# The modulation product as one-column matmuls instead of a VectorE accumulation

### Which function is being tuned?

```python
cond = silu(c)                                  # c: (1, 1024)
mod = cond @ w_mod[l] + b_mod[l]                # w_mod: (1024, 3072)
shift, scale, gate = split(mod, 3, -1)          # 1024 each
hn = rmsnorm(h, norm_g[l]) * (1.0 + scale) + shift      # (1024 tokens, 1024 channels)
u = hn @ w_in[l]                                # the large input projection
# u is split among four token mixers (RWKV-7, HGRN2, retention, RG-LRU),
# merged by sigmoid gates:
merged = sum(merge_gates[b] * (branches[b] @ w_branch[l, b]) for b in range(4))
h = h + gate * (merged @ w_out[l])
return rmsnorm(h, final_g)
```

### What was edited?

The eight `w_mod` blocks of a quarter are no longer accumulated on VectorE. TensorE multiplies each block, cut into four 128x128 pieces as weights, with one column of `cond`, and adds the eight blocks up in PSUM: 32 products of one column per quarter where there were four. The products of the next quarter are put between the products of this one, three, three and two blocks ahead of the steps `z` = 1, 2 and 3 of the quarter. A `w_mod` buffer is loaded again once TensorE has read it, not VectorE. The transposes use three pairs of banks instead of four, so that the modulation's bank is free from the start; the last transpose goes behind the first two blocks of quarter 0. On VectorE, the rounding of the first weights (`w4_hi[0]`, on ScalarE before) stands after the normalisation of tile 5, and `hn_low` of a quarter comes right after that quarter's `gains`. Most of the `warm` products go. In `first_products` the products with the low weights come in a loop of their own, after those with the high ones.

```diff
...
@@ -294,8 +292,6 @@
         def half_slots(s0, n):
             return [slot(s0 + i // 2)[:, HALF * (i % 2):HALF * (i % 2) + HALF] for i in range(n)]
 
-        acc = half_slots(0, 2) + half_slots(24, 2)
-        ones_column = st(3072, 1)
         w_mod = half_slots(2, 8)
         hn_f32 = [st(HALF * i, HALF) for i in range(4)]
         scratch = st(2048, T)
@@ -456,7 +452,7 @@
                 sp.dma_start(w4_raw[q], src).then_inc(s_w_landed[q % 2], 16)
                 for k in range(KT):
                     if q:
-                        sp.wait_ge(s_mod_acc, KT * (q - 1) + k + 1)
+                        sp.wait_ge(s_mod_read, KT * (q - 1) + k + 1)
                     src = w_mod_d[0, k * P:(k + 1) * P, 0:2 * D].rearrange("p (g c) -> p g c", g=2)
                     sp.dma_start(w_mod[k].rearrange("p (g c) -> p g c", g=2),
                                  src[:, :, q * 2 * P:(q + 1) * 2 * P]).then_inc(s_w_mod_landed[k], 16)
@@ -566,20 +562,20 @@
             def turn_x(i):
                 pe.wait_ge(s_xn_ready, i + 1)
                 for h in range(2):
-                    if i >= 4:
-                        pe.wait_ge((s_low_k_turned, s_high_k_turned)[h], i - 3)
+                    if i >= 3:
+                        pe.wait_ge((s_low_k_turned, s_high_k_turned)[h], i - 2)
                     for k4 in range(4):
                         k = 4 * h + k4
-                        last = pe.transpose(bank[2 * (i % 4) + h][:, k4 * P:(k4 + 1) * P],
+                        last = pe.transpose(bank[2 * ((i + 1) % 3) + h][:, k4 * P:(k4 + 1) * P],
                                             slot(XT + i)[:, k * P:(k + 1) * P], ident)
                     last.then_inc(s_xn_turned, 1)
 
-            def modulation(q):
-                pe.wait_ge(s_mod_acc, KT * (q + 1))
+            def modulation(q, k):
+                pe.wait_ge(s_w_mod_landed[k], 16 * (q + 1))
                 for o in range(4):
-                    last = mm(bank[MOD_BANK][:, 4 * q + o:4 * q + o + 1], acc[q][:, o * P:(o + 1) * P], ones_column,
-                              start=True, stop=True)
-                last.then_inc(s_mod_done, 1)
+                    last = mm(bank[MOD_BANK][:, 4 * q + o:4 * q + o + 1], w_mod[k][:, o * P:(o + 1) * P],
+                              cond[:, k:k + 1], start=(k == 0 and o == 0), stop=(k == KT - 1), skip_group_check=True)
+                last.then_inc(s_mod_read, 1)
 
             def first_products(z):
                 n, k = HN_ORDER[z]
@@ -588,9 +584,12 @@
                 h = slice(n * HALF, (n + 1) * HALF)
                 pe.wait_ge(s_hn_hi_ready, z + 1)
                 for b in banks:
-                    cols = slice(b % 4 * P, (b % 4 + 1) * P)
-                    mm(bank[b][:, :], w4_hi[q][:, kk, cols], hn_hi[:, k, h], start=(k == 0), stop=False)
-                    mm(bank[b][:, :], w4_lo[q][:, kk, cols], hn_hi[:, k, h], start=False, stop=False)
+                    mm(bank[b][:, :], w4_hi[q][:, kk, b % 4 * P:(b % 4 + 1) * P], hn_hi[:, k, h], start=(k == 0),
+                       stop=False)
+                pe.wait_ge(s_w4_lo_ready, q + 1)
+                for b in banks:
+                    mm(bank[b][:, :], w4_lo[q][:, kk, b % 4 * P:(b % 4 + 1) * P], hn_hi[:, k, h], start=False,
+                       stop=False)
                 pe.wait_ge(s_hn_lo_ready, z + 1)
                 for b in banks:
                     cols = slice(b % 4 * P, (b % 4 + 1) * P)
@@ -606,28 +605,31 @@
                                   start=(k == 0 and m == 0), stop=(k == KT - 1 and m == 2))
                 last.then_inc(s_proj_done, 1)
 
-            def warm(count, b):
+            def warm(count):
                 for _ in range(count):
-                    mm(bank[b][:, 0:P], ident, ident, start=True, stop=True)
+                    mm(bank[6][:, 0:P], ident, ident, start=True, stop=True)
 
             pe.wait_ge(s_ident_landed, 16)
-            warm(20, 0)
-            for i in range(NT):
+            warm(20)
+            for i in range(NT - 1):
                 turn_x(i)
-            pe.wait_ge(s_low_k_turned, 6)
-            for k in (3, 4, 5, 6, 7):
-                pe.wait_ge(s_mod_acc, k)
-                warm(3, 2)
-            pe.wait_ge(s_high_k_turned, NT)
-            modulation(0)
+            pe.wait_ge(s_cond_ready, 1)
+            for k in range(2):
+                modulation(0, k)
+            turn_x(NT - 1)
+            for k in range(2, KT):
+                modulation(0, k)
+            warm(4)
             pe.wait_ge(s_low_k_turned, NT)
-            warm(4, 2)
+            pe.wait_ge(s_high_k_turned, NT - 1)
             for q in range(QUARTERS):
                 pe.wait_ge(s_w4_hi_ready, q + 1)
-                pe.wait_ge(s_w4_lo_ready, q + 1)
                 for z in range(4 * q, 4 * q + 4):
-                    if z % 4 == 3 and q + 1 < QUARTERS:
-                        modulation(q + 1)
+                    if z % 4 and q + 1 < QUARTERS:
+                        for k in ((0, 1, 2), (3, 4, 5), (6, 7))[z % 4 - 1]:
+                            modulation(q + 1, k)
+                    if z == 1:
+                        pe.wait_ge(s_high_k_turned, NT)
                     first_products(z)
             pe.wait_ge(s_gains_ready, QUARTERS)
             last_bank()
@@ -1220,7 +1222,7 @@
             def low_k_turned(i):
                 act.wait_ge(s_xn_turned, 2 * i + 1)
                 nc.scalar.activation(x_turned[:, 0:4, i * P:(i + 1) * P],
-                                     bank[2 * (i % 4)][:, :].rearrange("p (k t) -> p k t", t=P), ACT.Copy)\
+                                     bank[2 * ((i + 1) % 3)][:, :].rearrange("p (k t) -> p k t", t=P), ACT.Copy)\
                     .then_inc(s_low_k_turned, 1)
 
             square_of_x(0)
@@ -1259,7 +1261,6 @@
                 nc.scalar.activation(slot(PROJ[ct])[:, halves(n)], bank[q][:, :], ACT.Copy).then_inc(s_evac, 1)
                 act.wait_ge(s_evac, after(s_evac))
 
-            first_w_high(0)
             act.wait_ge(s_low_k_turned, NT)
             for q in range(QUARTERS):
                 act.wait_ge(s_gains_ready, q + 1)
@@ -1541,7 +1542,6 @@
 
             MUL, ADD, SUB, MAX = ALU.mult, ALU.add, ALU.subtract, ALU.max
             dve.wait_ge(s_cond_ready, 1)
-            nc.vector.memset(ones_column, 1.0)
             dve.wait_ge(s_params_landed, 16)
 
             lam = pcs("lam")
@@ -1553,18 +1553,9 @@
             lb = pcs("lb")
             nc.vector.tensor_tensor(sc4, lb, lb, SUB).then_inc(s_params_ready, 1)
             dve.wait_ge(s_params_ready, after(s_params_ready))
-            def accumulate(q, k):
-                dve.wait_ge(s_w_mod_landed[k], 16 * (q + 1))
-                if k == 0:
-                    nc.vector.tensor_scalar(acc[q], w_mod[k], cond[:, k:k + 1], None, MUL).then_inc(s_mod_acc, 1)
-                else:
-                    nc.vector.scalar_tensor_tensor(out=acc[q], in0=w_mod[k], scalar=cond[:, k:k + 1],
-                                                   in1=acc[q], op0=MUL, op1=ADD).then_inc(s_mod_acc, 1)
-                dve.wait_ge(s_mod_acc, after(s_mod_acc))
-
             def gains(q):
                 b_mod, ks = pcs("b_mod"), slice(2 * q, 2 * q + 2)
-                dve.wait_ge(s_mod_done, q + 1)
+                dve.wait_ge(s_mod_read, KT * (q + 1))
                 mod4 = bank[MOD_BANK][:, 4 * q:4 * q + 4]
                 nc.vector.scalar_tensor_tensor(out=gs[:, ks], in0=mod4[:, 2:4], scalar=1.0,
                                                in1=b_mod[:, KT + 2 * q:KT + 2 * q + 2], op0=ADD, op1=ADD)\
@@ -1574,13 +1565,16 @@
                 nc.vector.tensor_tensor(gs[:, ks], gs[:, ks], pcs("norm_g")[:, ks], MUL).then_inc(s_gains_ready, 1)
                 dve.wait_ge(s_gains_ready, after(s_gains_ready))
 
-            def hn_low(z):
+            def first_f32():
+                dve.wait_ge(s_low_k_turned, NT)
+                nc.vector.tensor_scalar(hn_f32[0], x_turned[:, 0, halves(0)], gs[:, 0:1], sh[:, 0:1], MUL, ADD)\
+                    .then_inc(s_vector_step, 1)
+                return after(s_vector_step)
+
+            def hn_low(z, f32_made=None):
                 n, k = HN_ORDER[z]
-                if z == 0:
-                    dve.wait_ge(s_low_k_turned, NT)
-                    nc.vector.tensor_scalar(hn_f32[z % 4], x_turned[:, k, halves(n)], gs[:, k:k + 1], sh[:, k:k + 1],
-                                            MUL, ADD).then_inc(s_vector_step, 1)
-                    dve.wait_ge(s_vector_step, after(s_vector_step))
+                if f32_made is not None:
+                    dve.wait_ge(s_vector_step, f32_made)
                 dve.wait_ge(s_hn_hi_ready, z + 1)
                 nc.vector.tensor_tensor(hn_lo[:, k, halves(n)], hn_f32[z % 4], hn_hi[:, k, halves(n)].bitcast(F32),
                                         SUB).then_inc(s_hn_lo_ready, 1)
@@ -1589,8 +1583,8 @@
             def root_inverse(i):
                 two = slice(i, i + 2)
```

(36 more changed lines are left out.)

### What did one profiled run look like?

One profiled execution on the slowest core, in us unless ns is written; L12 is line 12 of the kernel. 1 busy time (PEld: TensorE's weight loads), 2 busy tenths in 40 slices (PEclk: granted clock), 3 DMA queues, 4 the chain that ended last, 5 costly groups with the idle time before them and its releaser, 6 DMA issues.

```text
span 480.2 us, 11523 instructions; the slowest of 8 cores (467.8 to 480.2 us)
## 1 busy us (share of the span) xinstructions
PE 440.5 (92%) x5010; PEld 296.3 (62%) x5010; DVE 303.5 (63%) x608; ACT 167.6 (35%) x295; POOL 58.9 (12%) x46
## 2 busy tenths in 40 slices
PE   5669897999999999999999899999999899979885
PEld 5568775888757677866745465555754455544444
DVE  0687776299998898766284455546366364655834
ACT  4824553500261627471302315164060160501202
POOL 0000003028523325531000000000000000000000
PEclk9878898999999999999999889999999999976998
DMA  8975683001202401161046967546154444496221
GB/s 214 309 235 180 190 234 88 1 1 43 67 22 50 126 0 45 44 141 60 3 123 143 262 202 220 178 148 205 49 173 136 132 134 139 141 254 217 89 87 44
DMA packets 37747, 61.63 MB, mean 128 GB/s; under 512 B 3520, under 2 KB 26304, under 8 KB 37696
## 3 DMA queue, kind: packets, MB, share of 16 engines
q1 hardware_dynamic: 36112, 55.59, 39.5%
q10 hardware_dynamic: 1584, 5.31, 3.8%
HBM read 60.36 MB, written 0.52 MB: 127 GB/s over the span
## 4 chain that ended last, share of the span: by engine, by line
PE 72%; DVE 12%; ACT 8%; issue 3%; DMA 3%; SPq 1%; DVEq 0%; ACTq 0%
PE bank L552 22%; PE bank L771 11%; DVE slots L1561 4%; PE bank L786 3%; PE bank L1193 3%; PE bank L1041 3%; PE bank L1027 2%; DMA slots<-in_x 2%; PE bank L685 2%; DMA slots<-in_w_in 1%; PE bank L667 1%; PE bank L711 1%; DVE hn_lo L1585 1%; PE bank L1100 1%; PE bank L605 1%
## 5 line engine op out<-in xcount | busy, mean ns | idle before, releaser
L771 PE MATMUL bank<-slots,hn_own 128*128 128x512 f32 x128 | 68.6, 629 | 1.3 <-ACT merge_sig L1342 1.3
L552 PE MATMUL bank<-hn_hi,w_hi 128*128 128x512 f32 x160 | 65.8, 412 | 0.0
L552 PE MATMUL bank<-hn_hi,w_lo 128*128 128x512 f32 x160 | 63.3, 396 | 0.0
L552 PE MATMUL bank<-hn_lo,w_hi 128*128 128x512 f32 x160 | 63.2, 395 | 0.0
L527 POOL CAST w_hi<-w_raw 128x512 fp32r<-128x512 f32 x20 | 19.9, 997 | 163.8 <-PE bank L552 90.4
L1291 ACT ACTIVATE slots<-bank 128x512 f32<-128x512 f32 x20 | 12.0, 598 | 68.1 <-PE bank L552 68.1
L552 PEld LDWEIGHTS bank<-hn_hi,w_hi 128*128 128x128 f32 x160 | 30.0, 188 | 8.6 <-issue 1.5
L529 POOL TENSOR_TENSOR w_lo<-w_raw,w_hi 128x512 fp32r<-128x512 f32 x20 | 34.9, 1745 | 1.6
L552 PEld LDWEIGHTS bank<-hn_lo,w_hi 128*128 128x128 f32 x160 | 30.1, 188 | 7.3 <-issue 0.7
L552 PEld LDWEIGHTS bank<-hn_hi,w_lo 128*128 128x128 f32 x160 | 30.1, 188 | 7.3
L1498 ACT ACTIVATE slots<-stage,tab 128x128 f32<-128x128 f32 x16 | 5.6, 394 | 77.2 <-DVE stage L2075 77.2
(11 more groups left out here) (311 smaller groups left out, 836.5 us busy)
## 6 DMA issues: line engine op xcount, KB each, us to landing
slots<-in_w_in SPq DMA_DIRECT2D x32, 512.0 KB, 4.0
slots<-in_w_mod SPq DMA_DIRECT2D x32, 256.0 KB, 4.0
w_raw<-in_w_in SPq DMA_DIRECT2D x20, 256.0 KB, 3.0
slots<-in_x SPq DMA_DIRECT2D x9, 512.0 KB, 9.3
slots<-in_w_branch SPq DMA_DIRECT2D x8, 512.0 KB, 4.2
slots<-in_w_out SPq DMA_DIRECT2D x8, 512.0 KB, 7.5
slots<-in_w_in SPq DMA_DIRECT2D x24, 128.0 KB, 5.7
w_raw<-in_w_in SPq DMA_DIRECT2D x4, 512.0 KB, 6.7
```

What stands on the lines that cost most here:

```text
L552: last = mm(bank[banks[n]][:, :], w[p][:, k4, :], h[:, k, n * HALF:(n + 1) * HALF], start=(p == 0 and k4 == 0 and q == 0), stop=(p == 1 an ...
L771: last = mm(bank[n][:, :], hn_own[:, k, 1:], w[:, n * HALF:(n + 1) * HALF], start=(k == 0), stop=(k == KT - 1))
```

### How long did it take before?

| quantity | value |
|---|---|
| time, median of 3 runs | 478.7 us (475.64 to 482.41) |
| profiled execution, its own time | 481.96 us |
| its span on the slowest core (core 7) | 480.2 us |
| spans of the eight cores | 467.8 to 480.2 us |
| PE (TensorE matmul) busy | 440.5 us, 92% |
| PEld (TensorE weight load) busy | 296.3 us, 62% |
| DVE (VectorE) busy | 303.5 us, 63% |
| ACT (ScalarE) busy | 167.6 us, 35% |
| chain that ended last | PE 72%, DVE 12%, ACT 8%, DMA 3%, issue 3% |
| in that chain, VectorE's accumulation of `w_mod` (L1561) | 4% of the span |

### What was expected?

The prediction took TensorE as the new limit: 12 us more to the last bank, plus 1 us for waits on gains, less 2 us at the start and about 1 us behind, net +10 us: 489 us, range 480 to 499.

### What happened to the run time?

Slower: a run takes 4.5% more time than it did.

The changed kernel took 498.82 us (median of 4 runs, 497.85 to 501.63), the kernel before 477.17 us beside it (median of 4 runs, 474.64 to 482.41). The ratio is 1.0449, with a 95% interval of 1.04 to 1.0497; the difference is 21.7 us.

What follows compares the result with a forecast made beforehand.

Steps and rivals of the forecast that it cites:

- VectorE had set the pace, and TensorE would be the limit: First products: VectorE's accumulations spaced quarters 13.3 us apart; afterwards TensorE limits, with 9.8 us of products per quarter plus modulation.
- the price of a record: One-column modulation products on TensorE: 134 ns a record, so 64 records, or 32 products, take 8.6 us per quarter.
- the step from a duration to the sum: First products to last bank: 3 x (9.8 + 8.6) + 9.8 + 5.6 make 70.6 us, plus 1 us; before, 59.3 us.
- the start: Before the first hn_hi: quarter 0's modulation follows the blocks as they land, without warming products before its last sum; 2 us off.
- from it to the first product: From the first hn_hi to the first product: 1 us.
- products of `w_in`: Steady products on TensorE: 233 ns each, 42 per quarter and 168 in all, 9.8 us per quarter.
- modulation among them: Three of the four quarters' modulations lie among the products on TensorE, 8.6 us each.
- last bank: End of the first products: 5.6 us for the last bank.
- come back by the end of the span: Behind the last bank: the rest shifts whole, but about 1 us comes back where VectorE is free earlier.
- The rival cause, work alone: Rival set up for the experiments: work moved to TensorE explains the loss, whatever the clock does; no chance given.
- strongest case for no slowdown: Records of 105 ns, first hn_hi at 34.4 us: last bank 2.6 us later, 481 us; chance of within 2%: 0.40.

### Why was the prediction right in direction and in its range, and half the size in its middle?

**Main cause.** The kernel became 21.7 us slower (498.82 against 477.17 us) for two reasons: the granted clock of TensorE falls to half under products of one column, which costs 15.0 us, and TensorE does more work where it is the limit, which costs the other 6.6 us, net of what the freed VectorE gives. Shown by one run: with 64 equal columns in each modulation product instead of one, and the same number of products in the same places, the granted clock stays at 1.00 from 28 to 97 us and the kernel takes 483.9 us. The range of 480 to 499 us held the time with 0.2 us to spare; the middle, 489 us, gave +10 us and not +21.7. That the range held is luck in part: the clock's fall was missing from the sum, and a price per one-column record that was too high made up for 5.1 us of it.

**Right: VectorE had set the pace, and TensorE would be the limit.** The forecast was that a quarter's 9.8 us of `w_in` products and its new modulation would fill TensorE without a gap. In the chain after the change nothing but TensorE stands from the first product of `w_in` at 42.36 us to the end of the last bank at 118.69 us. TensorE's share of the whole chain rose from 72% to 82%, VectorE's fell from 12% to 5%.

**Mis-sized: the price of a record, on the safe side.** The forecast took 134 ns per record from short groups of eight (1.07 us). In a stream of products a record takes 107 ns at the full clock (2.57 us for 24). In the kernel before, the groups of eight stood alone, between a wait for VectorE and VectorE's wait for them, and at the full clock too (granted clock 1.00 from 62 to 64 us). That their start and end made them dear is argued and not shown; inside a stream a short group was not dear: with most of these products left out, ten records took 1.01 us. The Trainium skill, "TensorE: Matmul & The Clock Gate", section "LDWEIGHTS (loading the stationary operand)", gives a weight load in ns as its number of columns divided by 1.2; an estimate by that page for 128 columns is 107 ns. The trace agrees with it at 1.00, and 64 or 128 moving columns changed the record little (109 and 112 ns), which fits a record that costs what its weight load does; no run shows the load alone as the limit. At 0.50 the trace shows 209 ns (10.03 us for 48), nearly twice that. At 107 ns the 192 records of three quarters would have been 20.6 us, not the 25.7 us of the forecast.

**Wrong: the step from a duration to the sum, which took the clock as given.** The forecast priced every product at full speed, except some of quarter 0, and saw no fall of the clock where TensorE never waits. The chain from 42.36 to 113.09 us is 70.7 us. The nine groups of one-column products take 23.0 us of it (2.57, 2.57, 1.68; 2.57, 2.78, 1.71; 2.57, 4.91, 1.68), 2.5 us more than at full clock; the 168 products of `w_in` take the other 47.7 us, where 168 x 233 ns are 39.2 us. That is 8.5 us that the forecast did not have. With 64 columns, at 1.00 throughout, the same 168 took 40.2 us, so 7.4 us of the 8.5 are the clock, and 9.9 us in all in this stretch. With most of the one-column products of quarters 1 to 3 left out, the clock was 1.00 from 44 to 95 us and the time 474.7 us: 24.2 us less than the changed kernel. 13.5 us of that are the products left out (126 records of 107 ns); the other 10.7 us are of the size of the 9.9 us of half clock.

**Wrong: the start.** The forecast took 2 us off, for the end of VectorE's sums in quarter 0 and of the warming products ahead of its last sum. It allowed for slow records, but only for some of the 64, and at 189 ns where they took 209 ns. The first `hn_hi` began at 40.93 us and not at 38.41, 2.5 us later. Of the 64 records the first 16 took 2.74 us and the other 48 took 10.03 us, and the last transposes between them ran at half clock as well (1.81 us, where the same eight took 0.88 us at 1.00, in the kernel with 64 columns). With 64 columns the same 64 records took 7.05 us and the first `hn_hi` began at 34.47 us: the early start was there to be had, at the full clock.

**The sum, with the measured terms.** On the slowest cores of the two profiles: first `hn_hi` +2.5 us (forecast -2), from it to the first product 1.4 us (forecast 1), products of `w_in` 47.7 us (39.2), modulation among them 23.0 us (25.7), last bank 5.6 us (5.6). The parts from the first `hn_hi` on make 77.8 us against 59.3 us before, 18.5 us more, and with the start the last bank ends 21.0 us later. Of that 1.4 us come back by the end of the span, which is 19.6 us longer; the forecast had 1 us. With 64 columns, on that kernel's slowest core, the first `hn_hi` began at 34.47 us, 6.5 us earlier than with one; the products of `w_in` took 40.2 us and the modulation among them 20.9 us, and the last bank ended at 102.27 us, 16.4 us earlier.

**The rival cause, work alone.** By the forecast's own sum at the measured 107 ns, and at a clock of 1.00, the loss would have been about 5 us; with 64 columns, where the clock held, it was 6.6 us, 1.2% (interval 0.9% to 1.49%). So the change would have been within 2% of the kernel before, had the clock held; that it was slower by 4.5% is the clock. The forecast's strongest case for no slowdown, 105 ns a record and a first `hn_hi` at 34.4 us for a time of 481 us, came out almost so with 64 columns (109 ns, 34.47 us, 483.9 us): it too took the full clock as given.

**What it says of the clock.** The Trainium skill, "TensorE: Matmul & The Clock Gate", section "Part 1: The HAM clock gate (the "warmup" mystery)", says that the throttled state is the default and that activity releases it. The trace agrees where TensorE was busy with 64-column products in 6.00 of 6 us (28 to 34 us) and the granted clock was 1.00. But a full busy time did not hold the clock in the changed kernel: from 28 to 40 us PE and PEld were each busy in 12.00 of 12 us, with products of one column, and the granted clock was 0.50.

**Open.** Why the clock fell after some groups of one-column products and not after others in the same kernel (on the slowest core 24 records took 2.57 us in four of six groups, 2.78 us in one and 4.91 us in one) was not tried, nor whether spreading them one by one among the `w_in` products would hold the clock.

### What carries over to other kernels?

Before work is moved to TensorE as products of very few columns, price it twice: the pace of such products in a stream at the full clock (107 ns a record here), and the neighbours' time should the clock fall, because the products around it pay as well. Read PEclk beside the busy time of the same windows; busy in 2.00 of 2.00 us at 0.50 is half the speed. Where the moving operand is one column, a wider one may be nearly free: 64 equal columns cost 2.62 us for 24 records instead of 2.57, and gave back 15 us.

### What was not expected of the hardware?

One core of the changed kernel (core 7) was spared in the start: its mean granted clock from 26 to 42 us was 0.79, where the other seven had 0.50 to 0.57, with the same program and the same work in this part. Its last bank ended at 112.30 us and theirs at 116.33 to 119.91 us, and its span was 480.9 us against 490.9 to 499.8. It is not the core as such: in another run of the same kernel the shortest was core 5, with 481.7 us. So the same sequence of instructions meets the fall of the clock at different moments on different cores, and the metric takes the slowest of eight.

128 columns per fp32 product cost hardly more than one (112 ns a record against 107), while eight transposes of 128 columns took 1.09 us, 136 ns each, in the same stretch. Those eight followed a wait; with 128 equal columns the next eight, between other products, took 0.87 us, 109 ns each. So a group next to a wait is a poor price list for products in a stream.
